# Residual layer with a causal convolution: the low parts of three weight units of its first pass on GpSimd instead of VectorE

## The chip, the cores and the metric

The kernel runs on one core of a Trainium2 chip. The metric is the device time of one execution in microseconds, as the median of several runs. The engines are TensorE (PE, with its weight loads as PEld), VectorE (DVE), ScalarE (ACT), GpSimd (POOL) and SyncE (SP), which here only issues DMA transfers. SBUF is the working memory; PSUM takes TensorE's results.

## What is computed

One pre-norm residual layer on 512 tokens of width 2048, in float32: a Conformer convolution module, then an MLP with squared ReLU of width 8192, each modulated by adaLN values from a conditioning vector `c`.

```python
cs = silu(c)
sh1, sc1, g1, sh2, sc2, g2 = split(cs @ ada_w + ada_b, 6)
h = rms_norm(x, norm1_g) * (1 + sc1) + sh1
u = h @ w_in + b_in
a, gt = split(u, 2)
u = causal_depthwise_conv(a * sigmoid(gt), w_dw, width=31) + b_dw
x = x + g1 * (silu(layer_norm(u, ln_g, ln_b)) @ w_out + b_out)
h = rms_norm(x, norm2_g) * (1 + sc2) + sh2
x = x + g2 * (square(relu(h @ w1)) @ w2)
out = rms_norm(x, final_g)
```

## The kernel before

Activations lie transposed, the 2048 channels as 16 chunks `k` of 128 partitions, 512 tokens along a row. Weights stream from HBM in units of 128x2048 (1 MB, 16 tiles of 128x128). TensorE multiplies in a rounded 32-bit format, so both factors are split in two: `whi` is the rounded weight and `wlo = raw - whi` what is left; `hhi` and `hlo` are the same for the activations. Each product is whi x hhi + whi x hlo + wlo x hhi, three matmuls of 128x512 for a tile.

The change lies in the **first pass**, which computes the first eight column blocks of `h @ w_in` from units 0 to 7. Unit q holds the rows of chunks 2q and 2q+1, and the eight PSUM banks gather over all units. At the same time the modulation has to be found that `h` itself needs: `cs @ ada_w` is computed by VectorE, one row block of 128x2048 at a time, as a multiplication by `cs` with a running sum (`ada_reduce`, line 1245), 32 of them for the shifts and scales of the first norm. The work on the engines, each of which runs its own list in order:

- SP issues the loads (lines 386 to 408): x, then for every unit the weight load (`load_unit0`, line 374), which waits until the low part of the unit two before is done (`wlo_done`), and behind it four adaLN rows (`load_ada0`, line 380), which wait until a slot was read.
- ACT forms, for chunk k, the scale and shift (lines 905 and 908), `h` (line 917) and its high part (line 875), and after each odd k the high part of the next unit (`split_hi`, line 855, `whi_done`).
- VectorE runs the loop of lines 1298 to 1307: for chunk k one reduction, x times rstd for chunk k+1 (line 1262), the low part of h (line 1251), a second reduction, and after odd k up to 11 the low part of a unit (`split_lo`, line 1267), units 1 to 6. Unit 0 comes before the loop. Unit 7 is done in two halves after it (lines 1311 and 1316), with the last two reductions between.
- PE runs per chunk eight matmuls with hhi, eight with hlo (both line 555) and eight with wlo (line 560). Before the low part of chunk 14 it waits until all 32 reductions are done (line 613).
- POOL makes an identity matrix and clears two buffers at the start, and then waits for the units of the next stage, whose low parts it forms (its own `split_lo`, line 1717), beside sums for the convolution.

`wlo_done` is one counter for all units: whoever finishes the low part of unit q raises it from q to q+1. Two buffers each of `whi` and `wlo` alternate by q % 2.

Later, in the MLP stage (700 to 1900 us), VectorE forms low parts of 128x1024 (line 1550), adds PSUM results (line 1633) and runs short reductions for the last gate (line 1647, 128x512), while POOL subtracts blocks of raw weights of 128x1024 (line 1766). In the convolution stage VectorE's steps are line 1341, with one input in SBUF and one in PSUM.

Of the kernel before, what the change touches and what calls it, by code (L numbers as in the profile page):

```python
# [9 lines left out]
ALU = mybir.AluOpType  # L10
# [6 lines left out]
KC = D // P  # L17
# [12 lines left out]
WS = 2  # L30
# [32 lines left out]
GLU_AT = {1: (4, 6), 2: (5, 14), 3: (6, 22), 5: (7, 3), 6: (8, 10), 7: (9, 16), 8: (10, 22), 10: (11, 8),  # L63
          11: (12, 15), 12: (13, 20)}
FIN_POOL = 11
SMALL_G1 = 2 * KC + 5 + 2

# [9 lines left out]
def trunk_kernel(nc, xT, c, w, ada, par, out):  # L78
# [3 lines left out]
    with ExitStack() as ctx:  # L82
        def sb(name, shape, dt=F32, scope=ctx):
            wide = int(np.prod(shape[1:])) % T == 0
            return scope.enter_context(nc.sbuf_tensor(name, shape, dt, align_bytes=ROW if wide else 32))

        def sem(name):
            return ctx.enter_context(nc.semaphore(name))
# [27 lines left out]
        whi = sb("whi", [P, WS, U], F32R)  # L116
        wlo = sb("wlo", [P, WS, U], F32R)
# [31 lines left out]
        def f(ap):  # L149
            return ap.bitcast(F32)  # L150

        def ch(buf, k, lo=0, n=T):

            return buf[:, bass.ds(k * T + lo, n)]
# [19 lines left out]
        whi_done = sem("whi_done")  # L174
        wlo_done = sem("wlo_done")
# [70 lines left out]
        def by_two(q):  # L246

            return q < A1 or B0 + 2 <= q

        def raw_slot(q):  # L250

            return raw[:, q % 2 if by_two(q) else q % RAW, :]
# [40 lines left out]
        def shifts_until(k):  # L293

            return next(j + 1 for j in range(8) if k < SH2_EARLY + sum(ADA_C0[:j + 1]))
# [68 lines left out]
        def _(sp):  # L364
# [156 lines left out]
            for g in range(2, LAST_PAIR + 1):  # L521
# [15 lines left out]
                if g < LAST_PAIR:  # L537
                    load_gate(gate_at(g + 1, 0))

            stores = [(fin_dve, 0, 1), (fin_dve, 1, 1), (fin_dve, 2, 1), (fin_dve, 3, 1), (fin_pool, FIN_POOL, 1),  # L540
                      (fin_dve, 4, 1), (fin_pool, FIN_POOL + 1, 1), (fin_dve, 5, 2), (fin_pool, FIN_POOL + 2, 1),
                      (fin_dve, 7, 2), (fin_pool, FIN_POOL + 3, 1), (fin_dve, 9, FIN_POOL - 9),
                      (fin_pool, FIN_POOL + 4, KC - FIN_POOL - 4)]
            for done, n, m in stores:
                sp.wait_ge(done, n + m - (FIN_POOL if done is fin_pool else 0))
                sp.dma_start(out_d[:, n:n + m, :], xf[:, n * T:(n + m) * T].rearrange("p (k t) -> p k t", t=T)
# [302 lines left out]
        def _(act):  # L849
# [201 lines left out]
            def x1_square(n):  # L1051
                act.wait_ge(x1_done, n + 1)
                if n >= 2:
                    act.wait_ge(ss1_done, n - 1)
                act.activation(x1_squares[n % 2][:], ch(xb, n), ACT.Square).then_inc(x1sq_done, 1)

            act.wait_ge(small, SMALL_G1 - 2)
            for n in range(8):
                bias_x(n)
            split_hi(B1 + 1)  # L1060
            for n in range(8):
                x1_square(n)
            act.wait_ge(small, SMALL_G1)
            for n in range(8, KC):
# [8 lines left out]
            def h2_hi(k):  # L1073

                if k >= SH2_EARLY:
                    act.wait_ge(small, SMALL_G1 + 3 + shifts_until(k))
                act.wait_ge(hf_ready, 2 * KC + k + 1)
                act.activation(ch(hhi, k), normed2[k % 4][:], ACT.Identity, bias=modb[:, M_SH2 + k:M_SH2 + k + 1]  # L1078
                               ).then_inc(hhi_done, 1)

            act.wait_ge(small, SMALL_G1 + 3)
            for k in range(4):
# [143 lines left out]
        def _(dve):  # L1226
# [15 lines left out]
            def ada_reduce(a):  # L1242
                wait_ada(dve, a)
                s = ada_slot(a)
                dve.scalar_tensor_tensor(s, s, 1.0, csb[:], ALU.mult, ALU.mult,  # L1245
                                         accum_out=mod[:, a:a + 1]).then_inc(ada_used, 1)
# [7 lines left out]
            def scale_x(k):  # L1254

                if k >= 2:
                    dve.wait_ge(hf_ready, k - 1)
                if k == 0:
                    dve.wait_ge(spread_done, 1)
                if k == 1:  # L1260
                    dve.wait_ge(rstd_done, 1)
                dve.tensor_tensor(scaled0[k % 2][:], ch(xb, k), rstd[:] if k else ps[:, 7, :], ALU.mult
                                  ).then_inc(scaled_done, 1)
# [34 lines left out]
            for k in range(KC - 2):  # L1298
                a = (4, ADA0, 6)[k] if k < 3 else 2 * k + 2
                if a < ADA0:  # L1300
                    ada_reduce(a)
                scale_x(k + 1)
                lo_part(k, k, h32[k % 2])
                if a < ADA0:
                    ada_reduce(a + 1)
                if k % 2 and k < KC - 3:
                    split_lo((k + 1) // 2)
            q = A1 - 1
            scale_x(KC - 1)
            dve.wait_ge(whi_done, q + 1)  # L1310
            dve.tensor_tensor(wlo[:, q % WS, 0:U // 2], raw_slot(q)[:, 0:U // 2], f(whi[:, q % WS, 0:U // 2]), ALU.subtract
                              ).then_inc(wlo_half, 1)
# [112 lines left out]
            for j in range(8):  # L1425
# [4 lines left out]
                for _ in range(ADA_B0[j]):  # L1430
                    ada_reduce(a)
                    a += 1
                    if a == M_G1 + KC // 2:
                        gate1(0, n_small)
            assert n_small + 4 == SMALL_G1
            assert M_G1 + KC // 2 <= a == ADA_B + ADA_LN + sum(ADA_B0)
# [16 lines left out]
            for j in range(8):  # L1453
# [6 lines left out]
                if j == 6:  # L1460
# [3 lines left out]
                                             b1p[:, KC:2 * KC], ALU.mult, ALU.add).then_inc(small, 1)  # L1464
                    dve.wait_ge(small, SMALL_G1 + 1)
                    dve.tensor_tensor(modb[:, M_SC2:M_SC2 + KC], modb[:, M_SC2:M_SC2 + KC],
# [241 lines left out]
            dve.wait_ge(spread_done, 5)  # L1708
            for n in range(FIN_POOL):
                dve.tensor_tensor(ch(xf, n), ch(xf, n), ps[:, 1, :], ALU.mult).then_inc(fin_dve, 1)  # L1710

        @block.gpsimd
        def _(pool):
            def split_lo(q, off=0):
                pool.wait_ge(whi_done, q + 1 + off)
                pool.tensor_tensor(wlo[:, q % WS, :], raw[:, q % RAW, :], f(whi[:, q % WS, :]), ALU.subtract
                                   ).then_inc(wlo_done, 1)

            def c_sums(c):  # L1720

                pool.wait_ge(conv_done, c + 1)
                pool.wait_ge(s1_done, c + 1)
                pool.tensor_tensor(s1[:], s1[:], ch(xb, c), ALU.add).then_inc(s1_done, 1)
                pool.wait_ge(csq_done, c + 1)
                pool.wait_ge(s2_done, c + 1)
                pool.tensor_tensor(s2[:], s2[:], sq[:], ALU.add).then_inc(s2_done, 1)

            pool.memset(ident[:], 0.0).then_inc(ident_clear, 1)
            pool.wait_ge(ident_clear, 1)  # L1730
            pool.affine_select(out=ident[:], in_=ident[:], compare_op=ALU.not_equal, fill=1.0, base=0,
                               pattern=[[-1, P]], channel_multiplier=1).then_inc(ident_set, 1)
            pool.memset(s1[:], 0.0).then_inc(s1_done, 1)
            pool.memset(s2[:], 0.0).then_inc(s2_done, 1)
            pool.wait_ge(wlo_done, A1 + 1)
            split_lo(A1 + 1)
            def side_sums(c):

                part, n0 = side_sum[c % 2], adds_until(c)
                for n, j in enumerate(SIDE[1:SIDE_LAST if c == KC - 1 else None]):  # L1740
                    cols = slice(TAPS - 1 - j, T)
                    pool.wait_ge(side_mul, len(SIDE) * c + n + 2)
                    if n:
                        pool.wait_ge(side_add, n0 + n)
                    pool.tensor_tensor(part[:, cols], part[:, cols], products[n][:, cols], ALU.add
                                       ).then_inc(side_add, 1)

            side_sums(0)
            for i in range(HALVES - 1):
                split_lo(A1 + i + 2)  # L1750
                if i in SIDE_AT:
                    side_sums(SIDE_AT[i])
                if i in SQUARE_AT:
                    c_sums(SQUARE_AT[i])
            side_sums(KC - 1)
            split_lo(B0 + 1)

            def term(g, n):

                out, of, by = ((0, 2, 0), (2, 3, 2), (3, 3, 0), (1, 3, 1))[n - 1]  # L1760
                if n == 1:
                    pool.wait_ge(s_lo, prod_at(g, 0) + 1)
                pool.wait_ge(t_done, 4 * g + n - 1)
                if n > 2:
                    pool.wait_ge(s_lo, prod_at(g, 1 if n == 3 else 4) + 1)
                pool.tensor_tensor(quarter(g, out), quarter(g, of), quarter(g, by), ALU.subtract).then_inc(t_done, 1)  # L1766

            for g in range(1, LAST_PAIR + 1):
                for n in range(1, 5):
                    term(g, n)  # L1770

            pool.wait_ge(fg_done, KC)
            pool.wait_ge(rstd_done, 5)
            for n in range(FIN_POOL, KC):
                pool.tensor_tensor(ch(xf, n), ch(xf, n), rstd[:], ALU.mult).then_inc(fin_pool, 1)
# [64 lines left out]
```

## Time and profile before

| | us |
|---|---|
| median of 3 runs (lowest to highest) | 1950.69 (1950.35 to 1953.99) |
| profiled execution | 1952.2 |
| its span | 1950.1 |
| TensorE busy | 1911.8 |
| VectorE busy | 1542.7 |
| ScalarE busy | 819.8 |
| GpSimd busy | 575.8 |

The span is the time from the first to the last instruction of the profiled execution; the execution's own time also holds what lies around it. Busy times of different engines overlap. A row of the timeline has the start of an instruction in us from the start of the span, its duration, the engine, the line of the code and the tile that it writes and reads; instructions of one engine overlap a little at their ends, so the time from one start to the next is somewhat shorter than the duration.

### The profile page before, as it was taken

Reading aid. Unit: us, or ns where it says so; the run is one execution under the profiler, and the core shown is the slowest. Engines: PE = TensorE matmul, PEld = TensorE weight load, DVE = VectorE, ACT = ScalarE, POOL = GpSimd, SP = SyncE. Lnnn points to the kernel's source line nnn. Section 1 sums busy time; section 2 is a strip of 40 time slices with the busy share of each in tenths; the row PEclk is TensorE's granted clock in tenths of the full one; section 3 lists DMA queues with packets and bytes.
Section 4 is the critical chain, followed back from the end, with each engine's and each line's share of the span. In section 5 each row is a group of like instructions: output and inputs, shape, how many; then the busy total and the mean of one; then the engine's idle time right before and its main releaser. Section 6 shows DMA issues by size and latency. Waiting matters only on the chain.

```text
span 1950.1 us, 22012 instructions
## 1 busy us (share of the span) xinstructions
PE 1911.8 (98%) x8432; PEld 1567.0 (80%) x8432; DVE 1542.7 (79%) x1677; ACT 819.8 (42%) x1011; POOL 575.8 (30%) x261
## 2 busy tenths in 40 slices
PE   7899999999999999999999999999999999999997
PEld 4678888878887878888888888888888888888886
DVE  7989999978898898768677686776867768677683
ACT  5455555553423344434334343343434434344343
POOL 0009999930000022322222222222222232222301
PEclk9999999999999999999999999999999999999998
DMA  9973222237797714222442224432244332342332
GB/s 389 401 273 109 100 94 95 99 149 292 299 408 281 295 67 172 102 97 102 150 151 100 98 98 147 145 114 97 98 139 146 109 108 97 135 152 103 109 130 86
DMA packets 83342, 308.87 MB, mean 158 GB/s; under 512 B 6705, under 2 KB 6961, under 8 KB 58673
## 3 DMA queue, kind: packets, MB, share of 16 engines
q1 hardware_dynamic: 83250, 307.64, 42.9%
q8 instruction: 57, 0.93, 0.2%
q14 instruction: 35, 0.29, 0.0%
HBM read 299.23 MB, written 8.39 MB: 158 GB/s over the span
## 4 chain that ended last, share of the span: by engine, by line
PE 84%; DVE 12%; issue 1%; ACT 1%; DMA 1%; SPq 1%; POOL 0%; POOLq 0%; DVEq 0%; ACTq 0%
PE ps L555 14%; PE ps L759 10%; PE ps L757 10%; PE ps L763 10%; PE ps L781 9%; PE ps L783 9%; PE ps L788 9%; PE ps L560 7%; DVE raw L1245 2%; DVE adar L1245 2%; DVE wlo L1267 2%; DVE ps L1341 1%; DMA raw<-w 1%; PE ps L821 1%; PE ps L822 1%
## 5 line engine op out<-in xcount | busy, mean ns | idle before, releaser
L1766 POOL TENSOR_TENSOR raw<-raw 128x1024 f32<-128x1024 f32 x116 | 315.3, 2718 | 1139.5 <-DVE wlo L1550 1136.1
L1550 DVE TENSOR_TENSOR wlo<-raw,whi 128x1024 fp32r<-128x1024 f32 x210 | 333.1, 1587 | 258.2 <-ACT whi L1108 258.0
L1108 ACT ACTIVATE whi<-raw 128x1024 fp32r<-128x1024 f32 x210 | 221.9, 1060 | 473.6 <-PE ps L763 327.7
L757 PE MATMUL ps<-hhi,whi 128*128 128x512 f32 x896 | 348.5, 389 | 0.0
L759 PE MATMUL ps<-hlo,whi 128*128 128x512 f32 x896 | 348.5, 389 | 0.0
L781 PE MATMUL ps<-whi,dhi 128*128 128x512 f32 x840 | 327.0, 389 | 1.5 <-DVE xb L1627 1.5
L783 PE MATMUL ps<-whi,dlo 128*128 128x512 f32 x840 | 326.8, 389 | 0.0
L555 PE MATMUL ps<-hlo,whi 128*128 128x512 f32 (+1 forms) x896 | 300.4, 390 | 7.1 <-DVE hlo L1251 7.1
L555 PE MATMUL ps<-hhi,whi 128*128 128x512 f32 (+1 forms) x896 | 301.2, 391 | 2.6 <-ACT hhi L1078 0.8
L1633 DVE TENSOR_TENSOR xb<-xb,ps 128x1024 f32<-128x1024 f32 x202 | 245.7, 1217 | 40.3 <-PE ps L788 40.3
L1341 DVE SCALAR_TENSOR_TENSOR ps<-xb,pr,ps 128x502 f32<-128x502 f32 (+22 forms) x358 | 230.8, 730 | 3.2 <-ACT ps L948 3.2
L788 PE MATMUL ps<-wlo,dhi 128*128 128x512 f32 x840 | 224.6, 389 | 1.2 <-DVE wlo L1550 1.2
L560 PE MATMUL ps<-hhi,wlo 128*128 128x512 f32 (+1 forms) x896 | 221.9, 389 | 1.2 <-DVE raw L1245 1.2
L763 PE MATMUL ps<-hhi,wlo 128*128 128x512 f32 x896 | 221.3, 389 | 0.0
L555 PEld LDWEIGHTS ps<-hlo,whi 128*128 128x128 f32 x896 | 167.7, 188 | 44.2 <-issue 7.1
L555 PEld LDWEIGHTS ps<-hhi,whi 128*128 128x128 f32 x896 | 167.5, 188 | 41.8 <-issue 4.3
L560 PEld LDWEIGHTS ps<-hhi,wlo 128*128 128x128 f32 x896 | 168.1, 188 | 36.5 <-issue 1.6
L759 PEld LDWEIGHTS ps<-hlo,whi 128*128 128x128 f32 x896 | 168.2, 188 | 35.0
L763 PEld LDWEIGHTS ps<-hhi,wlo 128*128 128x128 f32 x896 | 168.2, 188 | 34.9
L757 PEld LDWEIGHTS ps<-hhi,whi 128*128 128x128 f32 x896 | 168.1, 188 | 34.9
L1096 ACT ACTIVATE whi<-raw 128x1024 fp32r<-128x1024 f32 x112 | 118.6, 1061 | 176.3 <-PE ps L788 176.3
L781 PEld LDWEIGHTS ps<-whi,dhi 128*128 128x128 f32 x840 | 157.6, 188 | 35.4 <-issue 2.7
(192 smaller groups left out, 2122.1 us busy)
## 6 DMA issues: line engine op xcount, KB each, us to landing
raw<-w SPq DMA_DIRECT2D x112, 1024.0 KB, 6.7
raw<-w SPq DMA_DIRECT2D x128, 512.0 KB, 6.3
adar<-ada SPq DMA_DIRECT2D x36, 1024.0 KB, 7.4
raw<-ada SPq DMA_DIRECT2D x36, 1024.0 KB, 7.1
adaq<-ada SPq DMA_DIRECT2D x64, 256.0 KB, 3.3
xb<-xT SPq DMA_DIRECT2D x8, 1024.0 KB, 8.5
ada_h<-ada SPq DMA_DIRECT2D x4, 1024.0 KB, 17.9
ada_l<-ada SPq DMA_DIRECT2D x4, 1024.0 KB, 20.6
```

Of the source, the lines that this page charges most:

```text
L555: return pe.matmul(ps[:, bank, :], whi[:, slot, tile * P:(tile + 1) * P], x, start=first, stop=False, skip_group_check=True)
L560: return pe.matmul(ps[:, bank, :], wlo[:, slot, tile * P:(tile + 1) * P], x, start=False, stop=last, skip_group_check=True)
L757: pe.matmul(ps[:, bank, :], tile, ch(hhi, 8 * h + k), start=h == 0 and k == 0, stop=False, skip_group_check=True)
L759: pe.matmul(ps[:, bank, :], tile, ch(hlo, 8 * h + k), start=False, stop=False, skip_group_check=True)
L763: last = pe.matmul(ps[:, bank, :], ring(wlo, n)[:, k * P:(k + 1) * P], ch(hhi, 8 * h + k), start=False, stop=False, skip_group_check=True)
L781: pe.matmul(ps[:, bank + tt, :], form(dhi, i, j, tt), right, start=i < 4 and j == 0, stop=False, skip_group_check=True)
L783: pe.matmul(ps[:, bank + tt, :], form(dlo, i, j, tt), right, start=False, stop=False, skip_group_check=True)
L788: last = pe.matmul(ps[:, bank + tt, :], form(dhi, i, j, tt), ring(wlo, n)[:, j * T:(j + 1) * T], start=False, stop=False, skip_group_check ...
L1341: dve.scalar_tensor_tensor(out, ch(xb, c, 0, T - back), col("w_dw", c * TAPS + j), out, ALU.mult, ALU.add).then_inc(dv, 1)
L1550: dve.tensor_tensor(product_ring(wlo, n), quarter_tiles(g, OPERAND[i]), f(product_ring(whi, n)), ALU.subtract).then_inc(s_lo, 1)
L1633: dve.tensor_tensor(out, out, ps[:, bank:bank + 2, :], ALU.add).then_inc(evac, 1)
L1766: pool.tensor_tensor(quarter(g, out), quarter(g, of), quarter(g, by), ALU.subtract).then_inc(t_done, 1)
```

## The change

A table `POOL_FIRST` names units 4, 5 and 6. VectorE's loop leaves their low parts out, and POOL forms them ahead of its first work of the next stage, each after the counter has reached its unit and its high part is there. VectorE waits for the counter before it forms the first half of unit 7.

```diff
+POOL_FIRST = (4, 5, 6)
...
-                if k % 2 and k < KC - 3:
+                if k % 2 and k < KC - 3 and (k + 1) // 2 not in POOL_FIRST:
                     split_lo((k + 1) // 2)
             q = A1 - 1
             scale_x(KC - 1)
+            dve.wait_ge(wlo_done, q)
             dve.wait_ge(whi_done, q + 1)
...
             pool.memset(s2[:], 0.0).then_inc(s2_done, 1)
+            for q in POOL_FIRST:
+                pool.wait_ge(wlo_done, q)
+                pool.wait_ge(whi_done, q + 1)
+                pool.tensor_tensor(wlo[:, q % WS, :], raw_slot(q), f(whi[:, q % WS, :]), ALU.subtract
+                                   ).then_inc(wlo_done, 1)
             pool.wait_ge(wlo_done, A1 + 1)
             split_lo(A1 + 1)
```

VectorE's list around unit 4, before (`quad` holds the scaled x and h, `adar` and `raw` adaLN rows; line numbers are those of the kernel before):

```order
L1262 TENSOR_TENSOR quad<-xb,rstd 128x512 [waits hf_ready]
L1251 TENSOR_TENSOR hlo<-quad,hhi 128x512 [waits hhi_done]
L1245 SCALAR_TENSOR_TENSOR adar,mod<-adar,csb 128x2048 [waits ada0_in1]
L1267 TENSOR_TENSOR wlo<-raw,whi 128x2048 [waits whi_done]
L1245 SCALAR_TENSOR_TENSOR raw,mod<-raw,csb 128x2048 [waits ada0_in2]
```

and in the changed kernel, whose lines stand one lower:

```order
L1263 TENSOR_TENSOR quad<-xb,rstd 128x512 [waits hf_ready]
L1252 TENSOR_TENSOR hlo<-quad,hhi 128x512 [waits hhi_done]
L1246 SCALAR_TENSOR_TENSOR adar,mod<-adar,csb 128x2048 [waits ada0_in1]
L1246 SCALAR_TENSOR_TENSOR raw,mod<-raw,csb 128x2048 [waits ada0_in2]
L1263 TENSOR_TENSOR quad<-xb,rstd 128x512 [waits hf_ready]
```

The low part between the two reductions has gone; the same holds for units 5 and 6.

POOL's list from its start-up work to the next stage, before (`s` are the two cleared buffers, `pacc` a convolution sum):

```order
L1731 AFFINE_SELECT ident<-ident 128x128
L1733 MEMSET s 128x512
L1734 MEMSET s 128x512
L1717 TENSOR_TENSOR wlo<-raw,whi 128x2048 [waits whi_done,wlo_done]
L1745 TENSOR_TENSOR pacc<-pacc,quad 128x509 [waits side_mul]
```

and in the changed kernel:

```order
L1733 AFFINE_SELECT ident<-ident 128x128
L1735 MEMSET s 128x512
L1736 MEMSET s 128x512
L1740 TENSOR_TENSOR wlo<-raw,whi 128x2048 [waits whi_done,wlo_done] x3
L1719 TENSOR_TENSOR wlo<-raw,whi 128x2048 [waits whi_done,wlo_done]
L1752 TENSOR_TENSOR pacc<-pacc,quad 128x509 [waits side_mul]
```

Three low parts of the full 128x2048 have come in ahead of the first one of the next stage.

## Rows read from the trace of the kernel before

**Rows 1.** The page: busy us, share of the span, instructions; the chain by engine.
```profile
PE 1911.8 (98%) x8432; PEld 1567.0 (80%) x8432; DVE 1542.7 (79%) x1677; ACT 819.8 (42%) x1011; POOL 575.8 (30%) x261
...
PE 84%; DVE 12%; issue 1%; ACT 1%; DMA 1%; SPq 1%; POOL 0%; POOLq 0%; DVEq 0%; ACTq 0%
```

**Rows 2.** The chain that ended last, in order of time: start us, us, what.
```profile
31.99 2.21 DVE ada_h L1245 x2
...
76.99 2.21 DVE adar L1245 x2
79.20 2.20 DVE wlo L1267
81.41 2.21 DVE raw L1245 x2
...
122.16 4.43 DVE raw L1245 x4
...
126.73 2.06 PE ps L560 x8
```

**Rows 3.** Stretches: us, busy us by engine, granted clock (share of full), DMA share, GB/s.
```profile
32.00:80.00 48.00, 45.52 (x192) 35.77 (x191) 48.00 (x48) 22.61 (x36) 0.00 (x0) 0.98 1.01 427
80.00:126.00 46.00, 40.08 (x166) 29.99 (x164) 45.86 (x45) 19.28 (x30) 0.00 (x0) 1.00 0.86 333
```

**Rows 4.** Timeline of ScalarE and TensorE in the first pass; brackets: idle before, releaser.
```profile
75.32 1.90 ACT L855 ACTIVATE whi<-raw 128x2048 fp32r<-128x2048 f32 x1
...
84.96 2.08 PE L555 MATMUL ps<-hlo,whi 128*128 x8 [1.67 <-DVE hlo L1251]
...
126.73 2.06 PE L560 MATMUL ps<-hhi,wlo 128*128 128x512 f32 x8 [1.24 <-DVE raw L1245]
```

**Rows 5.** VectorE's groups by shape, 32 to 120 us: busy us, mean ns, idle before.
```profile
L1245 DVE SCALAR_TENSOR_TENSOR adar<-adar,csb 128x2048 f32<-128x2048 f32 x10 | 22.9, 2286 | 0.0
...
L1267 DVE TENSOR_TENSOR wlo<-raw,whi 128x2048 fp32r<-128x2048 f32 x6 | 13.7, 2286 | 0.0
```

**Rows 6.** Line 1717, convolution stage: ns min/median/max, first and last start.
```profile
L1717 POOL TENSOR_TENSOR wlo<-raw,whi x25: 4538/4632/4661, 142.8 to 404.7; 128x2048 fp32r<-128x2048 f32 x25
```

**Rows 7.** The same view of lines 1550, 1766 (MLP stage) and 1341 (convolution).
```profile
L1550 DVE TENSOR_TENSOR wlo<-raw,whi x210: 1210/1226/3414, 676.4 to 1866.2; 128x1024 fp32r<-128x1024 f32 x105
...
L1766 POOL TENSOR_TENSOR raw<-raw x116: 2369/2592/3282, 706.1 to 1861.6; 128x1024 f32<-128x1024 f32 x116
...
L1341 DVE SCALAR_TENSOR_TENSOR ps<-xb,pr,ps x358: 709/730/748, 140.2 to 405.0; 128x504 f32<-128x504 f32 x9, 128x502 f32<-128x502 f32 x9, 128x500 f32<-128x500 f32 x9, 128x498 f32<-128x498 f32 x9
```

**Rows 8.** Timeline of VectorE and GpSimd in the MLP stage, single instructions.
```profile
745.60 0.68 DVE L1647 SCALAR_TENSOR_TENSOR adaq<-adaq,csq 128x512 f32<-128x512 f32 x1
...
745.76 2.77 POOL L1766 TENSOR_TENSOR raw<-raw 128x1024 f32<-128x1024 f32 x1 [23.46 <-DVE wlo L1550]
...
746.21 3.40 DVE L1550 TENSOR_TENSOR wlo<-raw,whi 128x1024 fp32r<-128x1024 f32 x1
...
749.71 3.24 DVE L1550 TENSOR_TENSOR wlo<-raw,whi 128x1024 fp32r<-128x1024 f32 x1
...
751.95 3.26 POOL L1766 TENSOR_TENSOR raw<-raw 128x1024 f32<-128x1024 f32 x1
...
752.88 2.88 DVE L1647 SCALAR_TENSOR_TENSOR adaq<-adaq,csq 128x512 f32<-128x512 f32 x1
```

**Rows 9.** Timeline of SP: issues of loads in the first pass.
```profile
83.64 3.74 SPq L380 DMA_DIRECT2D raw<-ada  x2
87.43 0.43 SPq L374 DMA_DIRECT2D raw<-w  x1
```

**Rows 10.** Stretches between the convolution and its second product.
```profile
406.00:409.00 3.00, 2.88 (x27) 2.80 (x25) 1.82 (x3) 0.63 (x1) 3.00 (x1) 1.00 0.00 0
409.00:412.00 3.00, 3.00 (x16) 3.00 (x17) 0.83 (x5) 0.21 (x1) 0.24 (x1) 0.54 0.51 164
412.00:416.00 4.00, 4.00 (x21) 4.00 (x20) 2.58 (x4) 3.21 (x5) 0.00 (x0) 0.50 1.01 422
```

## Prediction

> **What bounds the kernel now.** I read the page first: TensorE is busy for 98% of the span and holds 84% of the chain that ended last, VectorE 12% [rows 1]. A share over the whole span says little about a change to the first 130 us, so I went to the chain in order of time. From 31.99 us on it is a run of VectorE instructions back to back, and only at 126.73 does it pass to TensorE [rows 2] (one link before 121.5 goes through ScalarE, for the h of chunk 14). The view by stretches says the same: VectorE is busy 48.00 of 48.00 us from 32 to 80 us and 45.86 of 46.00 from there to 126, TensorE 45.5 and 40.1, GpSimd not at all, and the DMA engines move 427 and 333 GB/s [rows 3]. So in the first pass VectorE sets the pace, with 0.14 us of idle time in 94, and TensorE waits for it: the longest wait, 1.67 us for a low part of h, is shown at 84.96 [rows 4]. Whatever lengthens VectorE's run moves the end of the pass; from 126.73 on TensorE carries the chain, so I take the shift one to one to the end.
>
> **What is removed.** Three 128x2048 subtractions leave VectorE, those of units 4, 5 and 6. The one of unit 4 stands in the chain at 79.20 and the next instruction at 81.41 [rows 2]: 2.21 us of the path each (2.286 us with its overlap into the next one [rows 5]), 6.63 us for three.
>
> **What is added on GpSimd.** The same subtraction there took 4.632 us (median of 25, 4.661 at most) [rows 6]. GpSimd is idle then [rows 3], so as engine time that is free. The question is what VectorE does meanwhile, and the rows of the later MLP stage answer it. There GpSimd's subtraction of 128x1024 takes 2.369 us at least and VectorE's 1.210 us at least, but VectorE's goes up to 3.414: 2.20 us more [rows 7]. Single cases show who waits: at 745.76 a GpSimd subtraction comes while VectorE's 0.68 us multiplication of 745.60 runs, needs 2.77 us instead of 2.37, and VectorE's next, issued at 746.21, takes 3.40 us. At 751.95 it repeats: the 0.68 us multiplication (line 1647, the same kind as line 1245: two SBUF inputs and a sum) takes 2.88 us, again 2.20 more [rows 8]. The two do not overlap, they take turns. VectorE's convolution steps, with one input in PSUM, stay between 709 and 748 ns while GpSimd works [rows 7], so the turn-taking concerns VectorE instructions that read two SBUF tensors. In the first pass all that VectorE does from 32 to 120 us is of that kind: adaLN reductions, scalings by rstd, low parts of h.
>
> So each GpSimd subtraction takes a turn out of VectorE's unbroken run. How long a turn of 128x2048 is, the trace does not show; I bound it. For 128x1024 it is 2.20 us, 0.17 less than the instruction's 2.369. The larger form lasts 4.632 - 2.369 = 2.263 us longer, so I take 2.20 + 2.26 = 4.46 us. The shortest delay in these rows is that of 749.71, 3.24 - 1.21 = 2.0 us [rows 8], and twice that, 4.0 us, is the lower end; the whole of the longest instruction, 4.66 us, is the upper. That the delay is smaller still, or none, I treat as rivals below. I take 4.46, which rests on two durations of the same operation. Per unit: 4.46 - 2.21 = **+2.25 us**, bounds +1.8 and +2.45. Three units: **+6.75 us**, bounds +5.4 and +7.35. The rule of the Trainium skill (SBUF — State Buffer, section "SBUF: two separate sides") is that GpSimd and a VectorE instruction with two SBUF inputs hold a shared port pair exclusively for the whole instruction. By it the turn would be the full 4.63 us and the sum +7.3 us, time 1958.0; the 2.20 us against 2.369 say a little less.
>
> **When the turns fall.** ScalarE writes the high part of unit 4 from 75.32 to 77.22 [rows 4], while VectorE is in the reduction that the chain has at 76.99 [rows 2]. GpSimd then waits for that one and gets its turn at 79.2, just where VectorE's own subtraction stood, until 79.2 + 4.46 = 83.7. VectorE's next reduction starts then instead of at 81.41. Units 5 and 6 repeat the pattern one and two units later.
>
> **What costs nothing.** TensorE wants the low part of unit 4 after its group of 84.96 [rows 4], and with 83.7 GpSimd is in time; that group itself starts 2.25 us later, at 87.2, with VectorE's low part of h. SP's load of unit 6 now waits on GpSimd's unit 4, with four adaLN loads queued behind it, but SP only reaches it at 87.43, after the loads of 83.64 that wait for VectorE [rows 9]. The same holds for unit 7. VectorE's new wait at line 1311 (for the low part of unit 6), with half a subtraction, the last two reductions and the low part of h behind it, finds GpSimd some 10 us done.
>
> **The sum.** The profiled execution took 1952.2 us with a span of 1950.1; span 1950.1 + 6.75 = 1956.85, execution 1958.95. The median of the runs is 1950.69, 1.5 below the profiled one; so I expect 1950.69 + 6.75 = **1957.4 us**, its own range 1956.1 to 1958.1 by the bounds. 0.2% of the time, about what a measurement of this kernel can tell from no change, is 3.9 us.
>
> **Rival 1: TensorE's clock falls too.** Its waits of 1.67 us grow to 1.67 + 2.25 = 3.9 us, once per unit, for three units. From 80 to 126 us, with waits of 1.67, the granted clock stayed at 1.00 [rows 3]. But at 409 us, where TensorE had run only the short sums of the statistics, it fell from 1.00 to 0.50 (from 2.4 to 1.2 GHz) for some 7 us [rows 10]. The Trainium skill (TensorE: Matmul & The Clock Gate, section "HAM oscillation — how this bites in real kernels") tells of matmul groups that start at half clock after each long wait for data. Seven microseconds at half speed lose 3.5 us of TensorE's work. After the first two turns the waits that are left swallow that. After the third, only what TensorE now waits before 126.73 does, 1.24 us [rows 4]; so up to 2.3 us stay, I take 2.0: 1959.4 us. For it: the waits more than double. Against: it has to hit the third.
>
> **Rival 2, on the other side: VectorE is not held up, and the kernel gets faster.** If VectorE's reductions ran on beside GpSimd's 128x2048 form, the whole 6.63 us would come off: 1944.1 us. DMA would allow it: the 333 GB/s of the last 46 us would become 333 x 46/39.4 = 389, and it moved 427 before [rows 3]. The Trainium skill (Perfetto Trace Analysis, section "Optimizing Scalar/DVE Operations") says that moving work from a saturated VectorE even to GpSimd may make sense, and adds that the shared port may spoil it. It decides from a hold of under 2.21 us per turn. Against it stand the 3.414 and 2.88 us of [rows 7, 8]; for it only that this very form never met a VectorE instruction with two SBUF inputs in this trace.
>
> **Rival 3: the turn is given back in pieces.** If GpSimd's longer instruction let VectorE in for about half of its time, the hold would be near 2.2 us and the time unchanged, 1950.7 us. Against it: 2.20 of 2.37 us were blocked.
>
> **How the numbers follow.** Forecast 0.68, rival 1 0.17, rival 2 0.08, rival 3 0.07 (0.06 of it within 0.2%, 0.01 above). Slower by over 0.2%: 0.68 + 0.17 + 0.01 = 0.86; same 0.06; faster 0.08. The range takes the forecast with its bounds and half a microsecond of scatter below, and rival 1 above: 1955.6 to 1960.0. Rivals 2 and 3 are left out, 0.15.
>
> **What would show it.** Right: three GpSimd subtractions of 4.6 to 6.6 us (with their wait for the turn) between 77 and 116 us; three VectorE reductions on line 1246, right behind them, of about 6.7 us instead of 2.29; all others unchanged; VectorE busy as before; three TensorE waits of about 3.9 us; the end of the pass, TensorE's group behind the last reduction, at 133.5 instead of 126.73; the stretches after it as long as before. Wrong: reductions that stay at 2.29 us beside GpSimd (rival 2), or are stretched by some 2 us each (rival 3), or a granted clock of 0.5 between 110 and 130 us (rival 1).

## The result and the profile after

The changed kernel takes 1958.47 us against 1951.12 of the kernel before (medians): ratio 1.0036, 95% interval 1.0026 to 1.0045, so it is slower by 5.1 to 8.8 us. 1957.4 us was forecast, with a range of 1955.6 to 1960.0. The profiled execution took 1958.47 us with a span of 1956.7. One of the changed kernel's seven executions took 3232.45 us, at a granted clock of 0.556; ratio and interval leave it out, and without it the median is 1958.20 us.

The page of the changed kernel shows little of it: VectorE is busy 6.8 us more than before although it lost three instructions, and GpSimd 18.7 us more [rows 1].

```profile
PE 1916.5 (98%) x8432; PEld 1570.2 (80%) x8432; DVE 1549.5 (79%) x1674; ACT 819.9 (42%) x1011; POOL 594.5 (30%) x264
...
PE 85%; DVE 12%; issue 1%; ACT 1%; POOL 0%; DMA 0%; POOLq 0%; DVEq 0%; ACTq 0%
```

The chain in order of time (start us, us, what) shows where it went. To be read against [rows 2]; the lines of the code stand one lower than before.

```profile
77.42 2.21 DVE adar L1246 x2
79.63 6.61 DVE raw L1246 x2
86.24 0.60 DVE quad L1263
...
95.28 6.61 DVE raw L1246 x2
...
110.94 6.62 DVE raw L1246 x2
...
118.83 3.78 PE ps L556 x8
...
134.27 1.81 PE ps L561 x8
```

Where the subtraction of unit 4 stood for 2.20 us there is now a reduction of 6.61 us, which before took 2.21: 4.40 us of standing still. It repeats at 95.28 and 110.94, for units 5 and 6. No other link of VectorE's run is longer. At 118.83 the chain leaves VectorE, earlier than before, and runs through TensorE to the end of the pass at 134.27 (134.10 in the timeline below, against 126.73 before [rows 4]).

The timeline of VectorE and GpSimd (start us, duration, engine, line; in brackets the idle time before) has the two sides of a turn:

```profile
77.34 2.28 DVE L1246 SCALAR_TENSOR_TENSOR adar<-adar,csb 128x2048 f32<-128x2048 f32 x1
...
77.80 6.29 POOL L1740 TENSOR_TENSOR wlo<-raw,whi 128x2048 fp32r<-128x2048 f32 x1 [75.39 <-ACT whi L856]
...
79.55 6.68 DVE L1246 SCALAR_TENSOR_TENSOR raw<-raw,csb 128x2048 f32<-128x2048 f32 x1
```

GpSimd's subtraction comes at 77.80, 0.46 us into VectorE's reduction of 77.34, waits for it, and ends at 84.09: 6.29 us instead of 4.63 [rows 6]. VectorE's next reduction, issued at 79.55, ends at 86.23, 2.14 us after GpSimd, which is about the 2.21 us that it needs by itself: it was held off until GpSimd was nearly through.

TensorE's long waits and the clock, by timeline and by stretches (us, busy us by engine, granted clock, DMA share, GB/s):

```profile
87.58 3.75 PE L556 MATMUL ps<-hlo,whi 128*128 x8 [3.86 <-DVE hlo L1252]
103.23 2.09 PE L556 MATMUL ps<-hlo,whi 128*128 x8 [1.80 <-DVE hlo L1252]
...
118.83 3.78 PE L556 MATMUL ps<-hlo,whi 128*128 128x512 f32 x8 [3.83 <-DVE hlo L1252]
```

```profile
86.00:90.00 4.00, 2.42 (x6) 1.99 (x7) 4.00 (x7) 0.68 (x2) 0.00 (x0) 0.56 0.66 227
90.00:93.00 3.00, 3.00 (x9) 2.35 (x8) 3.00 (x5) 2.95 (x3) 0.00 (x0) 0.50 0.86 306
93.00:96.00 3.00, 3.00 (x14) 2.44 (x13) 3.00 (x4) 1.22 (x4) 2.56 (x1) 0.95 0.99 412
...
115.00:118.00 3.00, 0.00 (x0) 0.00 (x0) 3.00 (x3) 0.39 (x1) 0.41 (x1) 0.87 0.64 268
118.00:121.00 3.00, 2.17 (x5) 1.79 (x6) 3.00 (x5) 0.00 (x0) 0.00 (x0) 0.50 0.77 248
121.00:124.00 3.00, 3.00 (x8) 2.32 (x8) 3.00 (x4) 2.92 (x4) 0.00 (x0) 0.50 0.89 289
124.00:127.00 3.00, 3.00 (x14) 2.42 (x14) 3.00 (x4) 1.22 (x4) 0.00 (x0) 0.99 1.01 415
```

The first and the third of these waits, 1.67 and 1.60 us before, have become 3.9, and after each the clock is at half (1.2 GHz): eight matmuls take 3.75 us instead of 2.08 [rows 4]. In the first case this uses up the next wait, which stays at 1.80. In the third TensorE catches up with VectorE only at the very end. The rows of the start and the end of VectorE's run, first of the kernel before:

```profile
31.90 2.28 DVE L1245 SCALAR_TENSOR_TENSOR ada_h<-ada_h,csb 128x2048 f32<-128x2048 f32 x1
...
124.28 2.29 DVE L1245 SCALAR_TENSOR_TENSOR raw<-raw,csb 128x2048 f32<-128x2048 f32 x1
```

and of the changed kernel, with TensorE's low part of chunk 14 behind it:

```profile
32.34 2.28 DVE L1246 SCALAR_TENSOR_TENSOR ada_h<-ada_h,csb 128x2048 f32<-128x2048 f32 x1
...
131.31 2.29 DVE L1246 SCALAR_TENSOR_TENSOR raw<-raw,csb 128x2048 f32<-128x2048 f32 x1
...
134.10 1.98 PE L561 MATMUL ps<-hhi,wlo 128*128 128x512 f32 x8
```

TensorE's low part of chunk 14 starts at 134.10, 2.79 us after the start of the last reduction (131.31), where before that was 126.73 - 124.28 = 2.45. So the clock cost 0.34 us. Together: the end of the pass comes 134.10 - 126.73 = 7.37 us later, of which 0.44 are the later start of this trace's run (32.34 against 31.90), 6.59 its greater length and 0.34 the clock. The rest of the program takes 1956.7 - 134.1 = 1822.6 us, before 1950.1 - 126.7 = 1823.4: what was lost in the pass was not won back, but for 0.8 us that I did not follow further.

### The profile page after: what moved, and what is told of

It reads as the page before. It is cut to its first block, busy times and chain, and to the rows that moved or that the text cites. A ratio compares the mean times of both kernels' runs of the same rounds, so it can differ in the third digit from the quotient of the medians.

```text
span 1956.7 us, 22016 instructions
## 1 busy us (share of the span) xinstructions
PE 1916.5 (98%) x8432; PEld 1570.2 (80%) x8432; DVE 1549.5 (79%) x1674; ACT 819.9 (42%) x1011; POOL 594.5 (30%) x264
## 4 chain that ended last, share of the span: by engine, by line
PE 85%; DVE 12%; issue 1%; ACT 1%; POOL 0%; DMA 0%; POOLq 0%; DVEq 0%; ACTq 0%
PE ps L556 14%; PE ps L760 10%; PE ps L764 10%; PE ps L758 10%; PE ps L782 9%; PE ps L784 9%; PE ps L789 9%; PE ps L561 7%; DVE raw L1246 3%; DVE adar L1246 2%; DVE wlo L1268 1%; DVE ps L1343 1%; PE ps L822 1%; PE ps L823 1%; PE ps L827 1%
## 5 line engine op out<-in xcount | busy, mean ns | idle before, releaser
L758 PEld LDWEIGHTS ps<-hhi,whi 128*128 128x128 f32 x896 | 168.2, 188 | 34.8
```

Of the source, the lines that this page charges most:

```text
L758: pe.matmul(ps[:, bank, :], tile, ch(hhi, 8 * h + k), start=h == 0 and k == 0, stop=False, skip_group_check=True)
```

## The experiments

Theory A is that of the forecast: a GpSimd instruction that reads SBUF and a VectorE instruction with two SBUF inputs take turns, VectorE's run sets the pass, and its length goes one to one into the time. Theory B: the loss comes from the changed waits (the counter that now hangs on GpSimd, and the loads, TensorE and VectorE behind it), not from the engines hindering each other. C: any use of SBUF by GpSimd hinders VectorE. D: once VectorE is relieved, the loads set the pace. Unless another kernel is named, each edit is to the changed kernel. The edits shown leave out the lines that make the 128x1 tile `dump2` and the counters `idle_add` and `wlo_part`, and in the run with idle additions the line `POOL_FIRST = (4, 5, 6)`.

The measure taken from the traces is VectorE's run from the start of the fifth reduction (the first of line 1245 on `ada_h`, 31.90 us before) to the start of the 32nd (124.28 before); it takes out the few tenths by which the traces start apart. Beside it stand the start of TensorE's low part of chunk 14 behind the 32nd reduction, and the median time with the one of the kernel before in the same comparison.

| kernel | run, us | against before | TensorE after 32nd, us | time, us | before, us | ratio (interval) |
|---|---|---|---|---|---|---|
| before | 92.38 | | 2.45 | | | |
| changed | 98.97 | +6.59 | 2.79 | 1958.47 | 1951.12 | 1.0036 (1.0026 to 1.0045) |
| e0_again | 98.99 | +6.61 | 2.44 | 1958.39 | 1950.81 | 1.0039 (1.0025 to 1.0053) |
| e1_none | 86.04 | -6.34 | 2.44 | 1945.25 | 1951.08 | 0.9975 (0.9965 to 0.9984) |
| e2_write | 86.72 | -5.66 | 2.45 | 1946.16 (one run) | 1951.08 | |
| e3_copy | 90.85 | -1.53 | 2.44 | 1948.59 (one run) | 1951.08 | |
| e4_other | 105.29 | +12.91 | 2.69 | 1962.87 | 1951.08 | 1.0061 (1.0044 to 1.0078) |
| e5_one | 94.59 | +2.21 | 2.77 | 1953.75 | 1950.81 | 1.0015 (1.0005 to 1.0025) |
| e6_five | 103.39 | +11.01 | 2.44 | 1962.85 | 1950.81 | 1.0060 (1.0043 to 1.0076) |
| e8_quarters | 98.73 | +6.35 | 2.44 | 1956.71 | 1950.81 | 1.0029 (1.0018 to 1.0039) |

**GpSimd without its subtractions.**

```diff
-                pool.tensor_tensor(wlo[:, q % WS, :], raw_slot(q), f(whi[:, q % WS, :]), ALU.subtract
-                                   ).then_inc(wlo_done, 1)
+                pool.memset(dump2[:], 0.0).then_inc(wlo_done, 1)
```

> GpSimd's three subtractions of the first pass are replaced by three clears of a 128x1 tile, which raise the same counter at the same places; the low parts of units 4 to 6 are left out (TensorE uses what stood in the buffer). Theory A (turns: a GpSimd instruction that reads SBUF and a VectorE instruction with two SBUF inputs exclude each other, and VectorE's run sets the pass): the three reductions of 6.68 us go back to 2.28, the wait of TensorE at the end of the pass moves from 134.1 to about 126.7 + 0.4 - 6.6 = 120.5 us, and the time is 1951.1 - 6.6 = 1944.5 us. Theory D (loads take over as the bound once VectorE is relieved): VectorE shows waits for DMA before its reductions, and the time falls by less, to 1946 to 1949 us.

```profile
79.44 2.29 DVE L1247 SCALAR_TENSOR_TENSOR raw<-raw,csb 128x2048 f32<-128x2048 f32 x1
...
120.71 2.08 PE L562 MATMUL ps<-hhi,wlo 128*128 128x512 f32 x8 [1.24 <-DVE raw L1247]
```

The timeline shows the reduction that had taken 6.68 us at 2.29, and the end of the pass at 120.71, as A has it. The time falls by 5.8 us; the interval is 3.1 to 6.8. D is there in traces only: VectorE waits once for a load, 0.2 us. So a subtraction that merely disappears from VectorE's list is worth nearly its full 2.2 us, and from VectorE's run to the time it goes one to one within what can be measured. With 6.34 against 6.63 us expected, 0.2 of the missing 0.3 us are that wait; the rest I did not follow.

**GpSimd writes and does not read.**

```diff
-                pool.tensor_tensor(wlo[:, q % WS, :], raw_slot(q), f(whi[:, q % WS, :]), ALU.subtract
-                                   ).then_inc(wlo_done, 1)
+                pool.memset(f(wlo[:, q % WS, :]), 0.0).then_inc(wlo_done, 1)
```

> In place of the three subtractions GpSimd fills the low part's buffer (128x2048) with zeros: it writes as much as before and reads nothing; the low parts of units 4 to 6 are left out. 
```profile
77.08 1.82 POOL L1740 MEMSET wlo<- 128x2048 f32 x1 [74.68 <-ACT whi L856]
...
78.85 2.28 DVE L1246 SCALAR_TENSOR_TENSOR raw<-raw,csb 128x2048 f32<-128x2048 f32 x1
```

GpSimd is at work from 77.08 to 78.90 beside the reduction of 76.64 to 78.92. The reduction has its usual 2.28 us, and the clear, with 1.82 us, is not longer than the 2.1 that its size let expect. C falls, in the one execution that there is of this kernel. That all three reductions stay at 2.28 agrees with the Trainium skill (SBUF — State Buffer, section "SBUF: two separate sides"), by which a VectorE instruction with two SBUF inputs collides only with GpSimd instructions that read SBUF. VectorE waited here 0.9 us for one load, the most of D that any run shows.

**GpSimd reads one tensor.**

```diff
-                pool.tensor_tensor(wlo[:, q % WS, :], raw_slot(q), f(whi[:, q % WS, :]), ALU.subtract
-                                   ).then_inc(wlo_done, 1)
+                pool.tensor_copy(wlo[:, q % WS, :], raw_slot(q)).then_inc(wlo_done, 1)
```

> In place of the three subtractions GpSimd copies the raw weights (128x2048) into the low part's buffer: one input instead of two; units 4 to 6 get wrong low parts, the subtraction is left out. Theory A with turns of the instruction's own length: the reductions behind it are stretched by the copy's duration less some 0.2 us; with a copy of 2 to 3 us the time is 1950 to 1953 us. If only GpSimd's second input made it collide, the reductions stay at 2.28 us and the time is about 1944.5 us.

```profile
76.83 3.58 POOL L1740 CAST wlo<-raw 128x2048 fp32r<-128x2048 f32 x1 [74.42 <-ACT whi L856]
...
78.59 3.97 DVE L1246 SCALAR_TENSOR_TENSOR raw<-raw,csb 128x2048 f32<-128x2048 f32 x1
```

The copy takes a turn too: the reduction is stretched by 3.97 - 2.28 = 1.69 us, three times. So one input is enough. The forecast of 1950 to 1953 us was a miss: it had taken the copy as 2 to 3 us long, a turn of 1.8 to 2.8. The copy's own length no row shows, as all three waited; its turn of 1.69 is shorter than the 2.21 us that VectorE saves, and 3 x (1.69 - 2.21) = -1.56 us is what VectorE's run shows (-1.53).

**Idle additions on buffers of GpSimd's own, in the kernel before.**

```diff
+            pool.wait_ge(s1_done, 1)
+            pool.wait_ge(s2_done, 1)
+            for q in POOL_FIRST:
+                pool.wait_ge(whi_done, q + 1)
+                for n in range(4):
+                    pool.wait_ge(idle_add, 4 * (q - 4) + n)
+                    pool.tensor_tensor(s1[:], s1[:], s2[:], ALU.add).then_inc(idle_add, 1)
+            pool.wait_ge(idle_add, 12)
             pool.wait_ge(wlo_done, A1 + 1)
```

> The kernel before, in which VectorE keeps all its low parts; GpSimd, after the high part of units 4, 5 and 6, adds two cleared 128x512 buffers of its own four times each, which nobody waits for in the first pass. Theory A: each of the 12 additions takes a turn of 1.28 - 0.17 = 1.1 us out of VectorE's run: 13.2 us, pass end at about 140 us, time 1951.1 + 13.2 = 1964.3 us, and some VectorE instructions of the pass 1.1 us longer. Theory B (the loss comes from the counter and the waits that hang on GpSimd's result, not from the engines hindering each other): nothing waits here, so 1951.1 us.

```profile
78.87 3.38 DVE L1269 TENSOR_TENSOR wlo<-raw,whi 128x2048 fp32r<-128x2048 f32 x1
82.17 3.37 DVE L1247 SCALAR_TENSOR_TENSOR raw<-raw,csb 128x2048 f32<-128x2048 f32 x1
85.46 0.08 DVE L1247 DVE_READ_ACCUMULATOR raw<-raw,csb 128x1 f32 x1
85.46 1.74 DVE L1264 TENSOR_TENSOR quad<-xb,rstd 128x512 f32<-128x512 f32 x1
87.12 1.74 DVE L1253 TENSOR_TENSOR hlo<-quad,hhi 128x512 fp32r<-128x512 f32 x1
...
80.17 3.21 POOL L1743 TENSOR_TENSOR s<-s 128x512 f32<-128x512 f32 x1
```

This parts A from B most clearly. Nothing in the pass uses these sums, VectorE's list is that of the kernel before, and still four VectorE instructions in a row are longer by 1.1 us each, whatever they are: a subtraction, a reduction, a scaling, a low part of h. GpSimd's second addition, of 80.17, takes 3.21 us, where GpSimd's convolution sums of about this size (128x506) take 1.28: it waits for the VectorE instruction between. Twelve turns cost 12.91 us, 1.08 each; the time is 11.8 us longer. B falls: the waits that the change adds are not needed for the loss.

**The changed kernel once more.**

> The changed kernel itself, for the part that TensorE's clock has in it. If the clock's fall depends on how the long waits happen to lie, this profile has the stretches at half clock in other places than the first (at 86.5 and 117.2 us), while VectorE's last reduction of the pass ends at the same 133.5 us to 0.5; the end of the pass lies between 133.6 us (no fall after the third turn) and 135.5, the time between 1956.9 and 1959.6 us. If it is tied to the code, the same places again.

```profile
84.00:87.00 3.00, 0.09 (x1) 0.12 (x2) 3.00 (x5) 0.39 (x1) 0.00 (x0) 1.00 0.16 38
87.00:90.70 3.70, 3.70 (x10) 2.89 (x11) 3.70 (x3) 1.62 (x3) 0.00 (x0) 0.54 0.92 301
90.70:94.00 3.30, 3.30 (x16) 2.74 (x15) 3.30 (x5) 2.20 (x3) 1.23 (x1) 0.99 0.95 380
...
115.00:118.00 3.00, 0.00 (x0) 0.00 (x0) 3.00 (x4) 0.39 (x1) 0.00 (x0) 1.00 0.56 183
118.00:121.40 3.40, 3.25 (x8) 2.57 (x9) 3.40 (x4) 1.02 (x2) 0.00 (x0) 0.51 0.90 311
121.40:124.00 2.60, 2.60 (x13) 2.14 (x12) 2.60 (x5) 2.57 (x4) 0.00 (x0) 0.99 0.79 299
```

Neither case came out as written. The clock falls at the same two waits as in the first execution, here of 3.87 and 3.80 us, and not at the one between, of 2.93. But it falls later: it is still at 1.00 until these waits are about to end (at 86.91 and 118.16), where in the first execution it fell 1.1 and 1.6 us before the end of the wait; and it stays low for some 3.4 us each time instead of 6.8. VectorE's run is the same to 0.02 us, and TensorE's low part of chunk 14 starts 2.44 us after the 32nd reduction, as in the kernel before. The end of the pass, 133.08 us, lies below the expected 133.6 to 135.5 because VectorE's run starts 0.69 us earlier in this trace (31.65 against 32.34). So the fall goes with the long waits, how long it lasts differs between the two executions, and at the end of the pass it cost 0.34 us in one and nothing in the other.

**One unit, and five.**

```diff
-POOL_FIRST = (4, 5, 6)
+POOL_FIRST = (6,)
```

> Only unit 6 on GpSimd, units 4 and 5 on VectorE again. Theory A: one turn of 4.40 us against one subtraction of 2.21: +2.2 us, VectorE's last reduction at 126.7 + 0.4 + 2.2 = 129.2, time 1953.3 us, up to 0.7 more if TensorE's clock falls after it. Theory B (one wait for GpSimd that then delays all the rest): the loss is not a third of 6.6.

and `POOL_FIRST = (2, 3, 4, 5, 6)`:

> Five units (2 to 6) on GpSimd. Theory A: 5 x 2.19 = +11.0 us, each turn stretching one reduction to 6.7 us, time 1951.1 + 11.0 = 1962.1 us, with up to 0.7 more by the clock. If the DMA engines, which are full until 80 us, set the pace of units 2 and 3, the first two turns cost less and the time is 1958 to 1961.

```profile
L1246 DVE SCALAR_TENSOR_TENSOR raw<-raw,csb x10: 2277/2286/6704, 53.3 to 136.4; 128x2048 f32<-128x2048 f32 x10
...
L1246 DVE SCALAR_TENSOR_TENSOR ada_l<-ada_l,csb x4: 2278/2288/6676, 42.0 to 76.8; 128x2048 f32<-128x2048 f32 x4
```

VectorE's run grows by 2.21 and by 11.01 us, that is by 2.21, 6.59 and 11.01 for one, three and five units: 2.20 each, with nothing that comes once. Each turn stretches one reduction, in the run with five from 2.28 to between 6.68 and 6.70 us (the rows above have its shortest, median and longest reduction in ns, for two of the buffers). That units 2 and 3 cost as much as the others, though the DMA engines are full until 80 us [rows 3], settles the doubt in the expectation: loads do not soften it. The times follow, +2.9 us (interval 1.0 to 4.9) and +12.0 (8.4 to 14.8).

**The subtraction in four pieces.**

```diff
+                for n in range(4):
+                    c = slice(n * T, (n + 1) * T)
+                    pool.tensor_tensor(wlo[:, q % WS, c], raw_slot(q)[:, c], f(whi[:, q % WS, c]), ALU.subtract
+                                       ).then_inc(wlo_part, 1)
+                pool.wait_ge(wlo_part, 4 * (q - 3))
+                pool.memset(dump2[:], 0.0).then_inc(wlo_done, 1)
```

> The same three subtractions in four pieces of 128x512 each, one counter step after the fourth. Theory A (turns from instruction to instruction): VectorE gets in between the pieces, so no VectorE instruction is stretched by more than about 1.1 us; the sum of the turns stays 4 x 1.1 = 4.4 us per unit or a little more, VectorE's last reduction ends at 133.5 to 135, TensorE's longest wait falls from 3.86 to about 2.8 us, and the clock stays at full in the pass. Time 1957 to 1959 us, without the fall's part. If GpSimd holds VectorE off until its whole list is through, the stretches stay 4.4 us.

```profile
80.32 3.38 DVE L1248 SCALAR_TENSOR_TENSOR raw<-raw,csb 128x2048 f32<-128x2048 f32 x1
83.63 0.08 DVE L1248 DVE_READ_ACCUMULATOR raw<-raw,csb 128x1 f32 x1
83.63 1.76 DVE L1265 TENSOR_TENSOR quad<-xb,rstd 128x512 f32<-128x512 f32 x1
85.31 1.75 DVE L1254 TENSOR_TENSOR hlo<-quad,hhi 128x512 fp32r<-128x512 f32 x1
86.98 3.37 DVE L1248 SCALAR_TENSOR_TENSOR raw<-raw,csb 128x2048 f32<-128x2048 f32 x1
```

VectorE gets in after every piece, each of its instructions is stretched by 1.1 us, and the sum stays: +6.35 us against +6.59. TensorE's longest wait falls to 2.70 us. The expectation that the clock would then stay at full was wrong: it stands at 0.51 between 87.5 and 91.0 us and at 0.54 between 118.0 and 121.6, though not behind the second wait of 2.70 us (at 102.76). In the copy's run, whose waits in the pass are at most 1.8 us, it stayed at full from 34.8 us to the end of the pass. The time, 1956.71 us, is 0.3 below the expected 1957 to 1959 and below that of the changed kernel, but the intervals overlap, and the pieces do not win back the loss.

A version that beats both kernels did not come out of this. Leaving the low parts out shows what there would be to gain, some 6 us, but every way of forming them that was tried takes more of VectorE's time than it gives back.

## Why the prediction was right

- **VectorE sets the pass**: right. Its run grew by 6.59 us and the end of the pass with it; relieved of the three subtractions it shrank by 6.34, and the time fell.
- **What is removed**, 2.21 us each: right, 6.34 of 6.63 us are seen to come off when nothing is added.
- **The turn**, 4.46 us from the 128x1024 case and the difference of two durations: measured 6.61 - 2.21 = 4.40. The upper bound, the whole instruction of 4.66 us, was a little high. By the rows the sum was 6.75; measured are 6.59. By the rule of the Trainium skill (SBUF — State Buffer, section "SBUF: two separate sides"), that the shared port pair is held for the whole instruction, an estimate of the sum was 7.3; the measured hold is a little shorter, 4.40 us of an instruction of 4.63. A turn comes with one GpSimd input as with two, 1.69 us for the copy, and with none when GpSimd only writes.
- **Where the turns fall**: right, at 79.55 to 83.95 for unit 4 (forecast 79.2 to 83.7; this trace runs 0.4 us late from the start), and on one reduction each.
- **What costs nothing**: right. From 58 to 140 us neither SP's loads nor VectorE's new wait appear among the links of the chain; the idle additions cost 1.08 us a turn although nothing hangs on them.
- **Rival 1, the clock**: it came, behind two of the three waits, but not at its price. The prediction had named a granted clock of 0.5 between 110 and 130 us as a sign against the forecast, and that sign is there (0.50 from 118 to 124 us); it does not tell the two cases apart, because the fall cost so little. I had 3.5 us lost and 1.24 us of slack after the third turn, so 2.0; measured are 0.34, 0.00 in the second profile. The slack term was too small. Before, TensorE's group behind the last long wait is

```profile
111.80 2.11 PE L555 MATMUL ps<-hlo,whi 128*128 128x512 f32 x8 [1.60 <-DVE hlo L1251]
```

and from there to 126.73 TensorE has 14.9 us for seven groups of eight matmuls at 1.82, that is 12.7 us of work and 2.2 of waiting, not 1.24. And of the 6.8 us at half speed 1.6 fell into the wait itself, which leaves 5.2, or 2.6 us of lost work, just above the 2.2. That the time stayed at the forecast's own value although the clock fell is in part luck: the forecast had left the fall out, and it was swallowed by slack that had not been counted.
- **Rivals 2 and 3**, no hindrance and a turn given back in pieces: excluded by the stretched reductions, each 4.40 us longer. With the subtraction really cut in four, each piece holds VectorE off for about 1.1 us, and the sum is the same.
- **The other signs**: of three long TensorE waits two came, 3.86 and 3.83 us, while the one between stayed at 1.80. VectorE's busy time is not as before but 6.8 us more, since the profile counts the time in which an instruction is held off as busy.
- **The time**: 1957.4 forecast against 1958.47 measured; from the medians side by side +6.75 against +7.35 (+7.1 by the median of 1958.20), with an interval of 5.1 to 8.8.

## What to carry to other kernels

Before work goes to GpSimd because it is idle, look in the trace for places where both engines run, and compare the shortest with the longest duration of the same VectorE instruction there: if the longest has nearly a whole GpSimd instruction more (here 2.20 us of 2.37 [rows 7]), expect that the two take turns, and that work which is moved is paid at GpSimd's price on VectorE's time. Here 2.2 us saved cost 4.4. Where VectorE has slack, or reads only one tensor from SBUF as in the convolution stage of this kernel (709 to 748 ns beside GpSimd [rows 7]), the move may pay; no run here tried that.

## What the runs showed beyond the expectation

- A GpSimd copy of 128x2048, with one input, holds VectorE off for 1.69 us; a clear of the same size, 1.82 us long, not at all.
- Each turn is handed over from instruction to instruction: with four short GpSimd instructions waiting, VectorE still got one in after each (3.38, 1.76, 1.75, 3.37 us).
- In the first pass, from 35 us on, TensorE's clock fell to 1.2 GHz at every wait of 3.8 us and more, at none of 1.3 to 1.8, and at only some between: with four pieces at those of 2.70 (until 87.19) and 2.65 us (until 118.26), but not at the other one of 2.70 (until 102.76); with five units at one of 2.97, not at those of 2.74 and 2.90; in the second execution of the changed kernel not at one of 2.93. It stayed low for some 3.4 us in one execution of the same kernel and 6.8 in another. What decides between them is not shown.
